# Two key units taken from the plain input with the first norm applied to their results, four score banks, and the later norms' rows made by TensorE

## The chip, the cores and the metric

The kernel runs on all 8 cores of one Trainium2 chip. Each core computes the shared front of the layer for all 512 tokens and the rest for its own 64 tokens. There is no exchange between the cores. The time is the device time of the slowest core, in microseconds.

## What is computed

One decoder layer for 512 tokens of width 1024, in float32. Cut to what matters:

```python
f1 = swiglu(modulate(x, sh1, sc1), ffn1_w_in, ffn1_w_out)
x  = layer_norm(ALPHA * x + 0.5 * g1 * f1, ln1_g, ln1_b)          # first norm
h  = modulate(x, sh2, sc2) @ w_mix_in
qa, kv_lat, qi, ki, wi, qb, kv6, gb, gm = split(h)                # kv6: kc, vc, ks, vs, kw, vw
ya = dsa_mixer(qa, kv_lat, qi, ki, wi, ...)                       # index logits pick 128 keys
yb = nsa_mixer(qb, kv6, gb, ...)                                  # compressed, selected, window
merged = sigmoid(gm_a) * (ya @ w_br_a) + sigmoid(gm_b) * (yb @ w_br_b)
x  = layer_norm(ALPHA * x + g2 * (merged @ w_mix_out), ln2_g, ln2_b)   # second norm
f2 = swiglu(modulate(x, sh3, sc3), ffn2_w_in, ffn2_w_out)
out = layer_norm(ALPHA * x + 0.5 * g3 * f2, ln3_g, ln3_b)              # last norm
```

## The kernel before

All weights come as a stream of 192 units of 128 x 1024 floats (512 KB each), in the order of `stream_units`. SyncE issues their loads in that order into `raw` slots: 12 at first, and further ones (`MORE_RAW`) where tiles of earlier stages are no longer needed. `buffers` works out which earlier unit each load has to wait for (`BEFORE`). SyncE stops at each such wait, so a later load can't overtake an earlier one.

The first half step and the key and value units work on all 512 tokens and are computed in a split form: ScalarE rounds a unit to `w_hi`, VectorE (GpSimd for four of them, `POOL_LO`) makes the rest `w_lo`, and TensorE does three products per chunk of 128 rows (L523 to L525), hi by hi, hi by lo and lo by hi. There are three pairs of `w_hi` and `w_lo`, so ScalarE can split a unit only when the unit three places ahead of it is done. The input is split in the same way into `u_hi` and `u_lo`. Units that concern only the core's own 64 tokens (`own_unit`, `own_pair`, L546) use plain fp32.

The order on each engine is written by hand, as one list of instructions with waits on semaphores.

- **Output units of the first half step** (`("out", 2, c)`, c from 0 to 7): TensorE makes chunk c of the result in bank 4 or 5, VectorE adds the residual (L1296, `z_done`), ScalarE squares (L969, `sq_done`), VectorE adds up sums and squares (`tmp[4]`, `tmp[5]`). TensorE may start unit c + 2 when `z_done` of unit c is there.
- **First norm**: TensorE sums over the partitions into two banks of 128 x 512 (L602, L606), ScalarE and VectorE make mean, variance and `1 / std` at that width, GpSimd subtracts the mean per chunk (L454), VectorE multiplies (L1321), ScalarE applies scale and shift (L915) and rounds (`u_hi`), VectorE makes `u_lo` (L1223). TensorE's units `small` and `lat` (index key, `wi`, gates; latent) take each chunk as it comes (L617 to L619).
- **Keys and queries**: then `ks`, `qi`, `kc`, query pairs 0 and 1, `vc`, query pairs 2 and 3, `kw`, the four index logits (L659), gate units, `vs`, and so on. ScalarE moves each result out of its bank (`kv_copy`); ahead of each copy it rounds the next unit (`ahead`), for which that unit's load must have landed. `kv_copy("vc")` so waits for the load of `vw`. It stands after the swap of the index queries, the copy of `wi` and `kv_std`.
- **Attention**: 12 items of scores, in three banks (`bank[i % 3]`); `scores(p)` of a pair waits for `exp_done` of 2p - 1.
- **Second norm and last half step**: TensorE makes `rest` and two gate rows with `by_rows` (8 products with the identity as the moving tile, L814). The four rows with the gains and shifts of the later norms (`rows`) are loaded from memory by two DMAs of 512 KB that repeat each row over 64 partitions (L399). They stand in SyncE's list ahead of unit 155.

The units are named in the diff by the same names. [rows ...] of the prediction refer to the section of rows below.

Of the kernel before, what the change touches and what calls it, by code (L numbers as in the profile page):

```python
# [29 lines left out]
P = 128  # L30
S = 512
# [37 lines left out]
def stream_units():  # L69
# [25 lines left out]
for _u, _n in enumerate(NAMES):  # L95
# [4 lines left out]
POOL_LO = [U[("kv", n)] for n in ("kc", "vc", "vs", "vw")]  # L100
# [8 lines left out]
    "xa": (U[("kv", "small")] + RAW + 4, 4),  # L109
# [8 lines left out]
    "inputs": (156, 160, 164, 168, 172, 176, 180, 184, 64, 68),  # L118
    "sources": (112, 116, 120, 124),
    "tmp": (72, 76, 80, 84),  # L120
    "merged": (96,),
# [44 lines left out]
def decoder_layer(nc, x_t, c_row, w_ada_t, vecs, consts, rope_tab, small_w, ln_rows, stream, out):  # L166
    ctx = ExitStack()
    with ctx:
# [18 lines left out]
        causal_b = sb("causal_b", [P, S], BF16)  # L187
        wi = sb("wi", [T, NI])
# [18 lines left out]
        def at(name, kb, shape, dt=F32):  # L207
# [17 lines left out]
        roped = [at(f"roped{i}", 88 + 2 * i, [P, S]) for i in range(2)]  # L225
        kc = at("kc", 92, [P, S])
        vc = at("vc", 94, [P, S])
        cmp_in = [at(f"cmp_in{t}", 96 + 4 * t, [P, CL2, 2, CW]) for t in range(2)]
        strip = [at(f"strip{i}", 104 + 2 * i, [P, W]) for i in range(2)]
        us = at("us", 108, [P, DC, T])  # L230
        acc = at("acc", 110, [T, S])
        ki2 = at("ki2", 112, [P, S])
        kvl = at("kvl", 114, [P, S])
        kvsq = at("kvsq", 116, [P, S])
        v_t = [at(f"v_t{i}", 118 + 2 * i, [P, S]) for i in range(2)]
# [6 lines left out]
        ys = [at(f"ys{m}", 88 + m, [P, HC, T]) for m in range(2)]  # L242
        hid = at("hid", 92, [P, CHID])
        hid_k = at("hid_k", 94, [P, 2, 2 * CW])
        hid_v = at("hid_v", 94.5, [P, 2, 4, CW])
        kcmp = at("kcmp", 95.5, [P, 2 * CW])
        gates = [at("gate_b", 96, [P, W]), at("gate_a", 104, [P, W])]
# [13 lines left out]
        rows = at("rows", 88, [P, 4, W])  # L261
        gate_rows = at("gate_rows", 100, [P, 2, W])
        z = at("z", 108, [P, W])
        zsq = at("zsq", 110, [P, W])
# [29 lines left out]
        ub_ready, uh_ready, u_ready, t_ready, centred = (sem(n) for n in ("ub_ready", "uh_ready", "u_ready", "t_ready", "centred"))  # L294
# [3 lines left out]
        stats_done, mean_ready, mean2_ready, var_ready, std_ready = (  # L298
            sem(n) for n in ("stats_done", "mean_ready", "mean2_ready", "var_ready", "std_ready"))
# [19 lines left out]
        gates_ready = sem("gates_ready")  # L319

        m_gated, m_turned, m_ready = (sem(n) for n in ("m_gated", "m_turned", "m_ready"))
        rows_loaded, rest_made, rest_ready, gate_row_made, gate_row_ready = (
            sem(n) for n in ("rows_loaded", "rest_made", "rest_ready", "gate_row_made", "gate_row_ready"))
# [33 lines left out]
        KV_BANK = {"small": 0, "lat": 1, "ks": 6, "kc": 0, "vc": 1, "kw": 6, "vs": 3, "vw": 0}  # L357
# [7 lines left out]
        H_BANK = [bank[0], bank[2]]  # L365

# [3 lines left out]
        def _(sp):  # L370
            def load_unit(u):
                v = BEFORE[u]
                if u == MORE_RAW["hidden"][0]:

                    sp.wait_ge(units_done, U[("kv", "small")])
                    sp.dma_start(cs_tab[:, :, :], rope_tab).then_inc(rope_loaded, 16)
                if u == MORE_RAW["xa"][0]:

                    sp.wait_ge(t_ready, DC)
                    sp.wait_ge(ub_ready, 2 * DC)  # L380
                    sp.wait_ge(res_ready, 1)
# [1262 lines left out]
```

## Time and profile before

| | |
|---|---|
| median of 3 runs | 623.89 us (622.03 to 624.31) |
| profiled execution | 621.58 us |
| its span, slowest core (cores 612.9 to 619.7) | 619.7 us |
| TensorE busy | 571.3 us (92%) |
| VectorE busy | 337.1 us (54%) |
| ScalarE busy | 204.2 us (33%) |
| GpSimd busy | 42.8 us (7%) |
| moved by DMA | 143.67 MB, mean 232 GB/s |

The profile shows one execution on its slowest core. A row of a timeline gives the start, the duration, the engine and line, the operation with what it writes and reads, how many instructions of that kind follow each other, and in brackets how long the engine sat idle before it and what it waited for. A fp32 product of TensorE has two records; one of the split form has one. The granted clock (PEclk) is the share of TensorE's full clock of 2.4 GHz. Durations overlap a little, since a next instruction starts before the last one has ended.

### The profile page before, as it was taken

The numbers are of one execution on the slowest core, as the hardware profiler recorded it, in microseconds if no ns is written. First come the engines' busy times: TensorE is split into PE (matmuls) and PEld (weight loads), VectorE is DVE, ScalarE is ACT, GpSimd is POOL, SyncE is SP. The second block draws the span as 40 slices with busy tenths as digits, with TensorE's granted clock in tenths as the row PEclk, the third lists the DMA queues.
The fourth block names the chain that finished last, engine by engine and source line by source line (L and its number), as shares of the span: only waits on it lengthen the run. The fifth ranks groups of instructions, "written<-read, shape, count | busy, mean of one in ns | idle before, by whom it ended". The sixth has DMA issues, their size and how long they took to land.

```text
span 619.7 us, 6914 instructions; the slowest of 8 cores (612.9 to 619.7 us)
## 1 busy us (share of the span) xinstructions
PE 571.3 (92%) x2667; PEld 400.7 (65%) x2667; DVE 337.1 (54%) x526; ACT 204.2 (33%) x314; POOL 42.8 (7%) x46
## 2 busy tenths in 40 slices
PE   2998999999999999999999999299989989799995
PEld 0876788888888888888888787186545445333421
DVE  2767555656565556656556477855689382310002
ACT  3344553211232322122232335476224465321200
POOL 0000000000000000000000000843720000000000
PEclk9999999999999999999999999689979999989998
DMA  7999944754665666566476222336849999999992
GB/s 198 345 291 328 330 158 170 260 179 173 237 238 183 246 231 204 189 238 237 159 250 236 102 103 102 136 89 222 315 133 284 336 344 319 330 297 331 345 313 92
DMA packets 40228, 143.67 MB, mean 232 GB/s; under 512 B 4610, under 2 KB 4866, under 8 KB 40068
## 3 DMA queue, kind: packets, MB, share of 16 engines
q1 hardware_dynamic: 40196, 143.23, 68.5%
q8 instruction: 21, 0.34, 0.2%
q14 instruction: 11, 0.09, 0.1%
HBM read 142.95 MB, written 0.26 MB: 231 GB/s over the span
## 4 chain that ended last, share of the span: by engine, by line
PE 79%; DVE 4%; DMA 3%; ACT 3%; issue 2%; DVEq 0%; SPq 0%; ACTq 0%
PE bank L523 18%; PE bank L525 18%; PE bank L524 18%; PE bank L546 14%; DMA raw<-stream 3%; PE bank L689 1%; PE bank L759 1%; PE bank L777 1%; PE bank L738 1%; PE bank L617 1%; DVE xa L1321 1%; PE bank L618 1%; PE bank L557 1%; PE bank L619 1%; ACT w_hi L879 1%
## 5 line engine op out<-in xcount | busy, mean ns | idle before, releaser
L1174 DVE TENSOR_TENSOR w_lo<-raw,w_hi 128x1024 fp32r<-128x1024 f32 x71 | 86.8, 1225 | 122.2 <-ACT w_hi L879 122.2
L879 ACT ACTIVATE w_hi<-raw 128x1024 fp32r<-128x1024 f32 x75 | 79.1, 1057 | 186.7 <-PE bank L525 173.4
L523 PE MATMUL bank<-u_hi,w_hi 128*128 128x512 f32 x336 | 131.4, 391 | 0.7 <-ACT tmp L935 0.7
L524 PE MATMUL bank<-u_lo,w_hi 128*128 128x512 f32 x336 | 130.8, 389 | 0.0
L525 PE MATMUL bank<-u_hi,w_lo 128*128 128x512 f32 x336 | 130.7, 389 | 0.0
L1197 DVE SCALAR_TENSOR_TENSOR ada<-ada,c_act 128x1024 f32<-128x1024 f32 x72 | 86.3, 1218 | 7.1 <-ACT c_act L926 6.9
L523 PEld LDWEIGHTS bank<-u_hi,w_hi 128*128 128x128 f32 x336 | 63.0, 188 | 17.8 <-issue 3.6
L525 PEld LDWEIGHTS bank<-u_hi,w_lo 128*128 128x128 f32 x336 | 63.1, 188 | 13.2
L524 PEld LDWEIGHTS bank<-u_lo,w_hi 128*128 128x128 f32 x336 | 63.1, 188 | 12.9
L523 PE MATMUL bank<-h_hi,w_hi 128*128 128x512 f32 x176 | 69.1, 393 | 1.2 <-DVE h_lo L1254 1.1
L525 PE MATMUL bank<-h_hi,w_lo 128*128 128x512 f32 x176 | 68.5, 389 | 0.0
L524 PE MATMUL bank<-h_lo,w_hi 128*128 128x512 f32 x176 | 68.5, 389 | 0.0
L523 PEld LDWEIGHTS bank<-h_hi,w_hi 128*128 128x128 f32 x176 | 33.0, 188 | 10.0 <-DVE h_lo L1254 2.4
L525 PEld LDWEIGHTS bank<-h_hi,w_lo 128*128 128x128 f32 x176 | 33.0, 188 | 7.0
L524 PEld LDWEIGHTS bank<-h_lo,w_hi 128*128 128x128 f32 x176 | 33.0, 188 | 6.8
L454 POOL TENSOR_TENSOR xa<-xa,tmp 128x512 f32<-128x512 f32 x8 | 11.4, 1459 | 317.0 <-ACT tmp L879 317.0
L546 PE MATMUL bank<-raw,us 128*64 128x512 f32 (+1 forms) x124 | 33.1, 584 | 0.0
L573 PE MATMUL bank<-u_hi,w_hi 128*128 128x512 f32 x64 | 18.3, 432 | 12.1 <-ACT w_hi L879 12.1
L879 ACT ACTIVATE h_hi<-tmp 128x512 fp32r<-128x512 f32 x22 | 13.9, 633 | 37.6 <-DVE tmp L1250 37.6
L577 PE MATMUL bank<-u_lo,w_hi 128*128 128x512 f32 x64 | 25.4, 397 | 0.0
L578 PE MATMUL bank<-u_hi,w_lo 128*128 128x512 f32 x64 | 25.3, 395 | 0.0
L573 PEld LDWEIGHTS bank<-u_hi,w_hi 128*128 128x128 f32 x64 | 12.6, 205 | 18.3 <-ACT w_hi L879 15.8
(261 smaller groups left out, 625.2 us busy)
## 6 DMA issues: line engine op xcount, KB each, us to landing
raw<-stream SPq DMA_DIRECT2D x127, 512.0 KB, 8.2
ada<-w_ada_t SPq DMA_DIRECT2D x72, 512.0 KB, 5.6
raw_inputs<-stream SPq DMA_DIRECT2D x20, 512.0 KB, 17.4
raw_xa<-stream SPq DMA_DIRECT2D x16, 512.0 KB, 13.4
raw_hidden<-stream SPq DMA_DIRECT2D x12, 512.0 KB, 13.1
raw_sources<-stream SPq DMA_DIRECT2D x8, 512.0 KB, 17.6
raw_tmp<-stream SPq DMA_DIRECT2D x8, 512.0 KB, 14.4
xa<-x_t SPq DMA_DIRECT2D x8, 256.0 KB, 9.4
```

Of the source, the lines that this page charges most:

```text
L454: tt(xa[:, k, :], xa[:, k, :], tmp[2][:, :], ALU.subtract).then_inc(centred, 1)
L523: mm(psum[:, :], hi[:, w], x_hi[:, k, :], start=k == 0, stop=False)
L524: mm(psum[:, :], hi[:, w], x_lo[:, k, :], start=False, stop=False)
L525: last = mm(psum[:, :], lo[:, w], x_hi[:, k, :], start=False, stop=k == count - 1)
L546: last = mm(psum[rows_of(half), :w], x[:, k, :], raw[SLOT[u]][:, j * w:(j + 1) * w], start=k == 0, stop=k == chunks - 1)
L557: last = nc.tensor.transpose(to[:, c * P:(c + 1) * P], src[:, c * P:(c + 1) * P], ident)
L573: mm(bank[j][:, :], hi[:, cols[j]], u_hi[:, k, :], start=k == 0, stop=False)
L577: mm(bank[j][:, :], hi[:, cols[j]], u_lo[:, k, :], start=False, stop=False)
L578: last = mm(bank[j][:, :], lo[:, cols[j]], u_hi[:, k, :], start=False, stop=k == DC - 1)
L879: return nc.scalar.activation(to, of, ACT.Copy, scale=scale)
L1174: tt(lo[:, :], raw[SLOT[u]][:, :], hi[:, :].bitcast(F32), ALU.subtract).then_inc(lo_ready, 1)
L1197: nc.vector.scalar_tensor_tensor(out=w, in0=w, scalar=1.0, in1=c_act[:, :], op0=ALU.mult, op1=ALU.mult, accum_out=mod[:, a:a + 1]).then_in ...
```

## The change

1. **The first two key units.** `small` and `lat` are now multiplied with the plain residual times the modulation's scale (`u_hi`, `u_lo` made chunk by chunk during the output units), and not with the normed input. The norm is applied to their results: `result * rstd - (mean * rstd) * column sums`, plus the shift's product (`uncentre`, `norm_cols`). The column sums are made by TensorE in 16 products of two columns after the fourth output unit (`cols_done`).
2. **The statistics** are made with the tokens on the partitions: 16 products of one column (`token_sums`), four small steps, and two products with a diagonal (`spread`) that bring `rstd` and `mean * rstd` back to 128 x 512. VectorE multiplies and subtracts per chunk; GpSimd does no part of it.
3. **Order.** The normed input goes to tiles of its own (`k_hi`, `k_lo`); `ks` and `kc` take each chunk as it comes. `kc` is ahead of `qi`, `vc` ahead of query pairs 0 and 1, `kw` ahead of pairs 2 and 3. VectorE, not GpSimd, makes `w_lo` of `kc` and `vc`. `kv_copy("vc")` stands right after `kv_copy("kc")`. Tiles change places, and the slots `xa` open five units later in the stream.
4. **Attention** uses four banks for its scores (`S_BANK`). The second gate is first copied out of its bank (`gate_read`), its sigmoid is done in place later.
5. **The later norms' rows** are made by TensorE with `by_rows` (`norm_row`) and copied by ScalarE (`row_copy`). The two DMAs are gone.

```diff
@@ stream_units and slots
-    names += [("kv", "ks")] + [("qi", i) for i in range(2)]
-    names += [("kv", "kc")] + [(n, i) for i in range(2) for n in ("qb", "qa")]
-    names += [("kv", "vc")] + [(n, i) for i in range(2, 4) for n in ("qb", "qa")]
-    names += [("kv", "kw")] + [("gm", 1, i, s) for i in range(2) for s in range(2)]
+    names += [("kv", "ks"), ("kv", "kc")] + [("qi", i) for i in range(2)]
+    names += [("kv", "vc")] + [(n, i) for i in range(2) for n in ("qb", "qa")]
+    names += [("kv", "kw")] + [(n, i) for i in range(2, 4) for n in ("qb", "qa")]
+    names += [("gm", 1, i, s) for i in range(2) for s in range(2)]
-POOL_LO = [U[("kv", n)] for n in ("kc", "vc", "vs", "vw")]
+POOL_LO = [U[("kv", n)] for n in ("vs", "vw")]
-    "xa": (U[("kv", "small")] + RAW + 4, 4),
+    "xa": (U[("kv", "small")] + RAW + 9, 4),
@@ sync
-                    for s in range(2):
-                        sp.dma_start(rows[rows_of(s), :, :], ln_rows[s].partition_broadcast(T)).then_inc(rows_loaded, 16)
@@ tensor
+                    if g == 2 and c == 3:
+                        for i, u in enumerate((U[("kv", "small")], U[("kv", "lat")])):
+                            wait_raw(pe, u)
+                            for k in range(DC):
+                                last = mm(bank[3][:, 2 * i:2 * i + 2], raw[SLOT[u]][:, k * P:(k + 1) * P], aff[:, 0:2, k], start=k == 0, stop=k == DC - 1)
+                            last.then_inc(cols_done, 1)
+            for k in range(DC):
+                pe.wait_ge(u_ready, DC + k + 1)
+                for n in ("small", "lat"):
+                    key_chunk(U[("kv", n)], bank[KV_BANK[n]], u_hi, u_lo, k)
+                if k == 0:
+                    ...
+                    token_sums(0, (tmp[4][:, :], xa[:, DC - 1, :]))
+                    ...
+                    token_sums(1, (tmp[5][:, :], tmp[6 + (DC - 1) % 2][:, :])).then_inc(stats_done, 1)
+                if k in (3, 4):
+                    spread(k - 3)
+            for k in range(DC + 1):
+                if k < DC:
+                    pe.wait_ge(u_ready, 2 * DC + k + 1)
+                    key_chunk(U[("kv", "ks")], bank[KV_BANK["ks"]], k_hi, k_lo, k)
+                if k:
+                    key_chunk(U[("kv", "kc")], bank[KV_BANK["kc"]], k_hi, k_lo, k - 1)
@@ tensor, after qi
+            pe.wait_ge(kv_evac, KV_NTH["lat"])
+            kv_unit("vc")
@@ tensor, scores
-                    pe.wait_ge(exp_done, 2 * p - 1)
+                    pe.wait_ge(exp_done, 2 * p - 2)
@@ scalar, per output unit c of the last group, after the Square
+                        copy(tmp[c % 2][:, :], xa[:, c, :], aff[:, 0, c:c + 1]).then_inc(ub_ready, 1)
+                        act.wait_ge(ub_ready, DC + c + 1)
+                        copy(u_hi[:, c, :], tmp[c % 2][:, :]).then_inc(uh_ready, 1)
@@ scalar
             kv_copy("kc")
+            kv_copy("vc")
             act.wait_ge(strip_turned, 1)
             ...
-            kv_copy("vc")
             kv_copy("kw")
@@ vector
+            def plain_lo(c):
+                dve.wait_ge(uh_ready, DC + c + 1)
+                tt(u_lo[:, c, :], tmp[c % 2][:, :], u_hi[:, c, :].bitcast(F32), ALU.subtract).then_inc(u_ready, 1)
+            for k in range(DC):
+                if k and k + 1 < DC:
+                    scale_chunk(k + 1)
+                dve.wait_ge(scaled, k + 1)
+                tt(xa[:, k, :], xa[:, k, :], bank[2][:, :], ALU.subtract).then_inc(t_ready, 1)
                 if k >= 2:
-                    input_lo(1, k - 2)
+                    input_lo(2, k - 2)
+                if k == 4:
+                    lo_until(U[("kv", "kc")])
+            def uncentre(i, name, first, to):
+                dve.wait_ge(units_done, U[("kv", name)] + 1)
+                step(tt(first, bank[KV_BANK[name]][:, :], tmp[2][:, :], ALU.mult))
+                nc.vector.scalar_tensor_tensor(out=to, in0=tmp[3][:, :], scalar=norm_cols[:, i, 0:1], in1=first,
+                                               op0=ALU.mult, op1=ALU.subtract).then_inc(uncentred, 1)
+            lo_until(U[("kv", "vc")])
+            dve.wait_ge(spread_read, 2)
+            uncentre(0, "small", tmp[4][:, :], tmp[5][:, :])
+            uncentre(1, "lat", kvsq[:, :], kvl[:, :])
```

## Rows read from the trace of the kernel before

**Rows 1.** The page: span, DMA share in 40 slices, one row of DMA issues.

```profile
span 619.7 us, 6914 instructions; the slowest of 8 cores (612.9 to 619.7 us)
...
DMA  7999944754665666566476222336849999999992
...
cs_tab<-rope_tab SPq DMA_DIRECT2D x1, 512.0 KB, 4.8
```

**Rows 2.** The chain that ended last: start us, us, what, xrecords.

```profile
385.36 1.83 PE bank L602 x4
...
451.12 2.44 PE bank L659 x4
453.56 5.40 PE bank L546 x16
...
464.67 3.58 PE bank L546 x16
...
490.57 0.45 PE bank L713 x4
...
526.53 1.77 PE bank L814 x32
...
542.16 10.50 PE bank L546 x40
```

**Rows 3.** TensorE's timeline, first norm, attention and tail.

```profile
400.87 0.77 PE L617 MATMUL bank<-u_hi,w_hi 128*128 128x512 f32 x1 [11.96 <-DVE u_lo L1223]
...
496.05 1.09 PE L738 MATMUL bank<-roped,q_f 64*64 64x512 f32 x8 [1.38 <-ACT tmp L1081]
...
503.46 1.09 PE L738 MATMUL bank<-roped,q_f 64*64 64x512 f32 x8 [0.92 <-ACT tmp L1081]
...
597.58 1.93 PE L546 MATMUL bank<-raw_tmp,hs 128*64 128x512 f32 x6 [0.36 <-DMA raw_tmp<-stream]
...
604.61 7.50 PE L546 MATMUL bank<-raw,hs 128*64 128x512 f32 x22 [0.39 <-DMA raw<-stream]
```

**Rows 4.** Windows: stretch, us, busy by engine, PEclk, DMA share, GB/s.

```profile
401.00:420.00 19.00, 19.00 (x74) 15.25 (x76) 12.31 (x16) 12.00 (x21) 9.52 (x7) 0.87 0.35 106
...
545.00:550.00 5.00, 5.00 (x24) 1.63 (x22) 0.00 (x0) 0.02 (x1) 0.00 (x0) 0.91 1.02 186
550.00:555.00 5.00, 5.00 (x28) 1.74 (x26) 0.80 (x2) 0.98 (x2) 0.00 (x0) 1.00 0.99 335
```

**Rows 5.** VectorE's timeline, output units and first norm.

```profile
378.46 1.23 DVE L1174 TENSOR_TENSOR w_lo<-raw,w_hi 128x1024 fp32r<-128x1024 f32 x1 [0.73 <-ACT w_hi L879]
379.61 0.74 DVE L1296 SCALAR_TENSOR_TENSOR xa<-bank,mod,xa 128x512 f32<-128x512 f32 x1
...
394.44 4.60 DVE L1321 TENSOR_TENSOR xa<-xa,tmp 128x512 f32<-128x512 f32 x3
...
402.38 0.68 DVE L1223 TENSOR_TENSOR u_lo<-tmp,u_hi 128x512 fp32r<-128x512 f32 x1
402.98 0.68 DVE L1321 TENSOR_TENSOR xa<-xa,tmp 128x512 f32<-128x512 f32 x1
```

**Rows 6.** ScalarE's timeline, output units, first norm, keys.

```profile
377.30 1.06 ACT L879 ACTIVATE w_hi<-raw 128x1024 fp32r<-128x1024 f32 x1 [0.36 <-PE bank L525]
...
397.40 0.81 ACT L915 ACTIVATE tmp<-xa,aff 128x512 f32<-128x512 f32 x1 [0.86 <-DVE xa L1321]
398.12 0.61 ACT L879 ACTIVATE u_hi<-tmp 128x512 fp32r<-128x512 f32 x1
...
428.45 2.98 ACT L879 ACTIVATE tmp<-bank 128x512 f32<-128x512 f32 x5
...
441.95 1.06 ACT L879 ACTIVATE w_hi<-raw 128x1024 fp32r<-128x1024 f32 x1 [8.61 <-DMA raw<-stream]
```

**Rows 7.** SyncE's queue: loads ahead of and with `vw`, and the row loads.

```profile
430.79 3.39 SPq L406 DMA_DIRECT2D raw<-stream  x5
...
528.75 1.89 SPq L399 DMA_DIRECT2D rows<-ln_rows  x2
```

More of the change, by code:

```diff
@@ L609, in _ @@
-            pair = [U[("kv", "small")], U[("kv", "lat")]]
-            for u in pair:
-                wait_lo(pe, u)
+                    if g == 2 and c == 3:
[4 more added lines that the diff above has]
+                            last.then_inc(cols_done, 1)
@@ new lines, in token_sums, with spread @@
+            def token_sums(n, parts_of):
+                for t in range(KT):
+                    for i, of in enumerate(parts_of):
+                        last = mm(bank[6][:, n * KT + t:n * KT + t + 1], of[:, t * P:(t + 1) * P], ones_d[:, :1], start=i == 0, stop=i == 1)
+                return last
+            def spread(n):
+                pe.wait_ge(diag_ready, n + 1)
+                mm(bank[(7, 2)[n]][:, :], ones_d[:, :], tmp[2 + n][:, :], start=True, stop=True).then_inc(spread_done, 1)
@@ L661, in _ @@
             gate_pair(1, 1)
-            pe.wait_ge(kv_std, 1)
+            pe.wait_ge(kv_evac, KV_NTH["kc"])
             kv_unit("vs")
@@ L839, in _ @@
             own_norm_stats(0)
+            norm_row(1)
+            norm_row(2)
             pe.wait_ge(own_normed, 1)
@@ L1132, in _, with row_copy @@
             copy(gate_rows[:, 1, :], bank[3][:, :]).then_inc(gate_row_ready, 1)
+            def row_copy(n):
+                act.wait_ge(row_made, n + 1)
+                copy(norm_rows[:, n, :], (bank[7], bank[2], bank[1], bank[3])[n][:, :]).then_inc(rows_ready, 1)
+            for n in range(3):
+                row_copy(n)
             def gated(s):
@@ new lines, in _ @@
+                    if g == 2 and c == 5:
+                        dve.wait_ge(cols_done, 2)
+                        nc.vector.tensor_copy(norm_cols[:, :, :], bank[3][:, :4].rearrange("p (u n) -> p u n", u=2))
+            plain_lo(DC - 2)
+            dve.wait_ge(stats_done, 1)
+            mean, sq, var, std, rstd = (ln_s[:, n, :] for n in (0, 1, 3, 4, 5))
+            step(nc.vector.tensor_copy(mean, bank[6][:, :KT]))
+            step(tt(sq, mean, mean, ALU.mult))
+            step(tt(var, bank[6][:, KT:2 * KT], sq, ALU.subtract))
@@ new lines, in _ @@
+            nc.vector.tensor_scalar(var, var, 0.0, EPS, ALU.max, ALU.add).then_inc(var_ready, 1)
+            plain_lo(DC - 1)
+            dve.wait_ge(std_ready, 1)
+            step(nc.vector.reciprocal(rstd, std))
+            mark(tt(mean, mean, rstd, ALU.mult))
+            for n, of in enumerate((rstd, mean)):
+                if n:
+                    hold()
+                nc.vector.scalar_tensor_tensor(out=tmp[2 + n][:, :].rearrange("p (t q) -> p t q", t=KT), in0=of.unsqueeze(2).to_broadcast([P, KT, P]),
+                                               scalar=float(D), in1=ident.unsqueeze(1).to_broadcast([P, KT, P]),
+                                               op0=ALU.mult, op1=ALU.mult).then_inc(diag_ready, 1)
```

276 lines of the change are left out of this document (147 added, 129 removed).

## The prediction

> **What bounds the kernel now.** I read first the page with its 40 slices [rows 1], then the chain that ended last [rows 2], then TensorE's timeline for the places where it waits [rows 3], then the windows [rows 4], and last the timelines of VectorE, ScalarE and SyncE around the change [rows 5 to 7]. TensorE is busy 571.3 of 619.7 us, so only its idle places, its slow places and the work put onto it can move the end. There are five such places. (1) The first norm: TensorE waits 11.96 us for the first `u_lo` [rows 3], and 401:420 then runs at a granted clock of 0.87 [rows 4]; 48 products of 0.227 us take some 12.8 us there and not 10.9, so 1.9 us more are lost. (2) The index logits: copies of `kw` on ScalarE hold the first Relu; the last two logits start at 451.12 and the gate units at 453.56, where 16 records cost 5.40 us and not the 3.58 that the same 16 cost later [rows 2]. (3) Attention, with waits of 1.38, 1.70 and 0.92 us [rows 3]. (4) The second norm, after which 40 records take 10.50 us and not 40/16 x 3.58 = 8.95 [rows 2]. (5) The last units, with four waits for weights of 0.36 to 0.44 us, 1.6 in all [rows 3]. The DMA line shows nines from about 480 us to 604 [rows 1], so the tail is near both bounds.
>
> **The output group of the first half step (up to 385.2).** Two things are added. TensorE gets 16 products of 2 columns after the fourth output unit, in fp32, so 32 records. The nearest row is 4 records of 64 columns in 0.45 us, 0.11 each [rows 2]: 3.6 us, all on the path, since TensorE has no gap here. Bounds: 1.8 (0.055 a record, as in the 32 of 1.77 us with 64-wide weights [rows 2]) and 6. The Trainium skill, TensorE: Matmul & The Clock Gate, section Back-to-back issue gap, puts 1 to 64 columns at about 60 cycles, 25 ns at 2.4 GHz; by it the 32 would cost 0.8 us as an estimate and the sum would be up to 2.8 us lower, but these rows show four times that.
> ScalarE gets two passes per chunk (scaled copy, rounded copy) and VectorE one subtraction. That closes a loop between them: `w_hi` to `w_lo` start 1.16, to the residual 1.15, to the Square 0.77 (0.74 and the semaphore) [rows 5, 6], to the scaled copy 0.55, to the rounded one 0.72 [rows 6], to the next `w_hi` 0.54: 4.89 us, against 4.08 for a unit of 18 products. A residual ends 3.05 after its `w_hi` starts, and the unit two later needs that bank, so there is 0.9 us of slack, and 0.81 is lost per chunk. The 3.6 us of new products let the loop catch up. Worked through unit by unit TensorE isn't stalled (last unit done at 388.8), but the last residual ends at 392.5 and, with the table load ahead of it, the last Square at 393.6 and not 387.3.
>
> **The first norm.** Removed: two wide sums, the wide mean and variance, the wide reciprocal (3.35 us) and POOL's eight subtractions, beside which VectorE's first three took 4.60 us [rows 5]. TensorE starts chunk 0 of `small` and `lat` at once (1.4 us), waits 2.2 for the last residual, makes 16 token sums (32 records, 3.6 us) to 396.2, then chunks 1 to 3 to 400.3. Beside those lie four [128, 4] steps, the root, the reciprocal and two diagonals, done at 399.8. `spread(0)` costs 0.91 (a 512-column fp32 product, as in the 4 records of 1.83 us [rows 2]): VectorE starts `scale_chunk` at 401.3. It then has 24 passes, 0.60 apart as at 402.38 and 402.98 [rows 5] (I take 0.61), so 14.6, plus `kc`'s `w_lo` 1.15, the wait for `spread(1)` 1.0, and 0.9 at the end where ScalarE's two passes per chunk are not covered: the last `k_lo` at 419.0, against about 411.4 for the last `u_lo` before. Meanwhile TensorE has finished `small` and `lat` at 407.6 and is one unit pair richer: it waits 2.2 for `kc`'s `w_lo` (issued behind chunk 4) and ends `ks` and `kc` at 421.6, `qi` at 423.5. Before, it had the same five units at 427.4. So 3.9 us are ahead here: 12 idle become 4.4, the slow clock is avoided, and 3.6 + 1.8 are paid.
>
> **What that gain runs into.** `vc` waits for `kv_evac` of `lat`. VectorE still has `w_lo` of `vc` (its `w_hi` comes behind ScalarE's two spread copies: 421.1, 422.3) and four passes of `uncentre` (425.1); ScalarE then needs an Identity, copies, swaps, an Identity, a Square: 427.4. TensorE waits 3.9 us and the gain is gone. Then `vc` 5.45, turns and mean square 1.55, query pairs 0 and 1 3.58: 438.0.
> Now the moved `kv_copy("vc")`. It is ahead of the swap of the index queries, of `kv_std` and of `kw`'s copies on ScalarE, and it holds `w_hi` of `vw`. ScalarE already waits 8.61 us for that load before, to 441.95 [rows 6], but there with those three behind it already done. The load is the 98th of the stream, and by the slot list it now goes out when `qa` 1 is done, at 438.0; SyncE issued the same five loads between 430.79 and 434.18 before [rows 7], and the last had landed by 441.95, some 8 us after it left; a load alone took 4.8 [rows 1]. Now they leave over a longer time: bounds 4.8 and 8.3, taken 7.3: 445.3. Behind it `w_hi` 1.0, `vc` 0.5, swap 1.1, `wi` and root 0.7, five `kw` copies 3.0 (as the five of 2.98 [rows 6]), Relu 0.6: 452.2 against 451.1. So `kw`'s product placed earlier on TensorE doesn't help: gate units start at +1.1. For the lower clock after the 3.9 us wait, 1.8 at most (5.40 - 3.58), I take 0.9: **front +2.0**. Bounds: -4 (the load at once, ScalarE free when `kw` is done at 443.5: first Relu at 447.2) and +6 (0.69 per VectorE pass, +1.9, both clock losses whole, products 6 us).
> Other moved loads: the `xa` slots open after `res`, now behind `us` on POOL, near 421 and not 411, but five units later in the stream; the gate units read them at 454, so that is covered by 20 us.
>
> **Attention.** The fourth bank removes at most the waits of 1.38 and 0.92 [rows 3]; the first lies beside VectorE's factors, which don't come earlier, and the 1.70 is `cmp_t`. The new gate copy (0.6) lies before the first exponentials, and their table load follows it. **-0.4**, bounds -2.3 and +0.6.
> **Rows made by TensorE.** Eight products cost 0.89 (1.77 for 16 [rows 2]). Three of the four lie in the 4.5 us wait of the second norm, the fourth is on the path: **+0.9** (to 1.5). With that wait filled by 2.7 us the clock may hold: of 10.50 - 8.95 = 1.55 I take **-1.0**, bounds 0 and -1.6.
> **The two row loads removed.** They are issued at 528.75 [rows 7]; 545:550 moves 186 GB/s against 335 after it [rows 4]. 1.05 MB at 335 are 3.1 us, the lost rate 149 x 5 / 335 = 2.2: 5.3 us of transfer. But TensorE waits only 1.6 in the tail, so **-1.6**. This is the point where most of a real saving is hidden: transfers lose 5.3 us, the end can gain 1.6 unless TensorE itself comes earlier.
>
> **Sum.** +2.0 - 0.4 + 0.9 - 1.0 - 1.6 = -0.1. The profiled execution took 621.58 us (span 619.7 and 1.9 around it); so 621.5. The median shown is 2.3 above it: 623.8.
>
> **Rivals.** A: the front gain stays. For it: 14 us of idle and slow clock are visibly there, and every loss above is on ScalarE or SyncE. If the `vw` load comes with 4.8 us and ScalarE's chain is 2 us shorter, or the wait for `kv_evac` is short, the front is -2 to -4, and the transfers leave room for it: -4 - 2.1 = -6.1, 617.7. Against: the load can't be issued before `qa` 1. Chance 0.36. B: slower. One mechanism: VectorE's 24 passes bound the first norm and TensorE, fed at 1.9 us per chunk against 1.36, falls to the lower clock. Each us by which the last `k_lo` comes after 419 goes whole into the Relu. It decides from 422.5 on: 0.69 per pass gives 420.9, ScalarE's `w_hi` in chunk 4 and the 1.8 of clock the rest: front +6, sum +3.9 to +5, 628. Chance 0.26. C: the row loads bound the tail more than the waits show: -5.3 in all; it needs TensorE earlier too and so is part of A. Forecast (gain given back at `vw` and `kv_evac`): 0.38.
> 0.5% is 3.1 us, about what a measurement of this kernel can tell from no change. Faster are A, same the forecast, slower B. The likeliest one's own range is 620.7 to 626.9; with both signs the range is 616 to 629.
>
> **What would show it.** Right: 32 short records of about 3.6 us after the fourth output unit; last Square about 5 us behind the last unit; VectorE's passes 0.61 apart with the last `k_lo` near 419; a wait of some 4 us ahead of `vc`; ScalarE idle 8 us or more before `w_hi` of `vw`, with `kw` done 5 us before its copies; gate units near 455; no wait for weights after 590. Wrong: `vw` landed before 441, `kw` copied as it ends, gate units before 451 (A), or a clock under 0.8 in 405:430 (B).

## The result and the profile after

The kernel after takes 626.65 us (median of 10, 624.84 at the least), the kernel before beside it 622.32: a ratio of 1.0073, 95% interval 1.0042 to 1.0104. It is slower, by 4.3 us; the forecast was no change. The profiled executions took 624.84 and 621.58 us. In some executions of any kernel one die runs throughout at a lower granted clock and takes some per cent longer; such executions are not compared, and where nearly all were like that (e6, and e9 to e16) only single cores and the stretch up to attention are read, and the ratios of these runs (e6 0.9952, 0.9888 to 1.0016; e9 1.0041, 0.997 to 1.0111; e11 0.997, 0.968 to 1.026; e12 0.9936, 0.9898 to 0.9974) carry no argument.

The page's slices after the change, whose DMA row answers to that of [rows 1]:

```profile
PEclk9999999999999999999999988799969999999998
DMA  7999945955676677566685322512958999999993
```

Below, times of two kernels are laid side by side from an anchor, the start of VectorE's first memset ahead of the third output group (355.79 before, 355.70 after), since what lies ahead of it is the same and shifts by some us between executions. Each number is the start of a row, minus the anchor, on core 0 ("out end": the end of the last output record; "tail": first `out2` product to the last statistics).

```
                    out end  last logits  attention  hid2   out2   tail  last statistics
before                 29.6         95.3      137.3  186.4  229.6  29.1  258.7
after                  33.5        103.9      144.4  194.3  236.7  25.5  262.3
```

So on core 0 the front costs 8.5 us up to the logits and 7.2 up to attention, attention adds 0.8, the second norm with the rows gives back 0.8 and the tail 3.6: +3.6. One core alone can be early or late by up to 3 us through the granted clock: attention starts 134.3 to 137.6 behind the anchor on the eight cores before (median 136.4) and 144.0 to 147.1 after (median 145.6), which makes the front +9.2 by the medians. A difference of one or two us in this table means something only where all cores are named.

The end itself hangs on the last load of weights. The chain that ended last before the change, for comparison with the one after it further down:

```profile
591.64 18.49 DMA raw<-stream
...
610.17 1.95 PE bank L546 x6
...
614.52 0.57 PE bank L837 x2
```

The last load lands at 610.13, 254.3 behind the anchor, and the last statistics start 4.4 us later. After, it lands at 613.58 (257.9) and the statistics again start 4.4 us later. It is 4.4 us on every core of both kernels. The 150th load of the stream lands 182.0 behind the anchor before and 190.1 after, so the late front pushed the stream back by 8.1 us, and without the two row loads the stream won back 4.5 by its end: again +3.6.

Now the places. TensorE in the output group and the first norm:

```profile
368.97 3.63 PE L597 MATMUL bank<-aff,raw 128*128 128x2 f32 x32
...
392.47 0.35 PE L604 MATMUL bank<-ones_d,tmp 128*128 128x1 f32 x2 [1.95 <-DVE xa L1357]
394.25 3.15 PE L604 MATMUL bank<-ones_d,tmp 128*128 128x1 f32 x16
...
412.58 0.50 PE L617 MATMUL bank<-k_hi,w_hi 128*128 128x512 f32 x1 [0.83 <-DVE k_lo L1279]
416.12 0.80 PE L617 MATMUL bank<-k_hi,w_hi 128*128 128x512 f32 x1 [2.56 <-DVE w_lo L1229]
...
430.83 0.50 PE L519 MATMUL bank<-k_hi,w_hi 128*128 128x512 f32 x1 [0.27 <-ACT kvsq L1044]
```

The 11.96 us of [rows 3] are gone; 1.95, 0.83, 2.56 and 0.27 are left. But the windows (as in [rows 4]: us, busy of PE, PEld, DVE, ACT, POOL, granted clock, DMA share, GB/s) show what else TensorE does:

```profile
389.00:397.00 8.00, 6.05 (x38) 5.50 (x37) 3.86 (x6) 6.07 (x9) 0.00 (x0) 0.86 0.88 261
397.00:404.00 7.00, 7.00 (x23) 5.52 (x23) 3.84 (x10) 0.20 (x1) 0.00 (x0) 0.68 0.27 82
404.00:416.00 12.00, 8.72 (x34) 5.73 (x32) 9.81 (x16) 6.96 (x10) 0.00 (x0) 0.97 0.02 7
416.00:424.00 8.00, 7.88 (x23) 6.26 (x24) 6.25 (x11) 6.27 (x11) 0.94 (x1) 0.62 0.22 66
...
447.00:462.00 15.00, 8.38 (x28) 2.00 (x28) 6.67 (x7) 7.37 (x15) 10.25 (x13) 0.80 0.74 258
```

Behind the waits of 1.95 and 2.56 us the granted clock falls (windows of 0.68 and 0.62), and the products come 0.43 us apart, the lower of the two levels (1.2 GHz), instead of 0.227 (2.4 GHz); behind those of 0.83 and 0.27 it does not. The second half of the token sums takes 3.15 us for 16 records, and chunks 1 to 3 run slowly ahead of `spread(0)`; so VectorE, which has the diagonals ready, waits for it. VectorE (as [rows 5]):

```profile
404.50 1.29 DVE L1395 TENSOR_TENSOR xa<-xa,bank 128x512 f32<-128x512 f32 x2 [3.10 <-PE bank L610]
406.75 0.69 DVE L1406 TENSOR_TENSOR xa<-xa,bank 128x512 f32<-128x512 f32 x1 [0.95 <-PE bank L610]
...
414.84 1.22 DVE L1229 TENSOR_TENSOR w_lo<-raw,w_hi 128x1024 fp32r<-128x1024 f32 x1 [0.52 <-ACT w_hi L917]
...
421.69 1.29 DVE L1279 TENSOR_TENSOR k_lo<-tmp,k_hi 128x512 fp32r<-128x512 f32 x2 [0.53 <-ACT k_hi L917]
```

SyncE and ScalarE around the load of `vw` (as [rows 7] and [rows 6]):

```profile
431.04 2.26 SPq L412 DMA_DIRECT2D raw_xa<-stream  x4
433.35 10.12 SPq L412 DMA_DIRECT2D raw<-stream  x6
```

```profile
438.18 2.98 ACT L917 ACTIVATE tmp<-bank 128x512 f32<-128x512 f32 x5
452.42 1.06 ACT L917 ACTIVATE w_hi<-raw 128x1024 fp32r<-128x1024 f32 x1 [11.26 <-issue]
453.50 0.60 ACT L917 ACTIVATE vc<-bank 128x512 f32<-128x512 f32 x1
454.12 1.11 ACT L917 ACTIVATE q_turn<-bank 32x128 f32<-32x128 f32 x4
455.26 0.17 ACT L917 ACTIVATE wi<-bank 64x4 f32<-64x4 f32 x1
455.33 0.67 ACT L1071 ACTIVATE kvsq<-bank,eps 128x512 f32<-128x512 f32 x1
455.90 2.98 ACT L917 ACTIVATE tmp<-bank 128x512 f32<-128x512 f32 x5
458.90 1.07 ACT L1077 ACTIVATE tmp<-bank 64x512 f32<-64x512 f32 x2
```

The load of `vw` is the fifth of the six: it leaves at 442.08, when `qa` 1 is done, and lands at 452.35. ScalarE stands for 11.26 us with `vc` (done at 436.6) and `kw` (done at 447.4) waiting behind that one rounding. The chain that ended last shows how the Relu passes it on, and what the rows and the tail give back (as [rows 2]):

```profile
459.55 2.44 PE bank L679 x4
461.99 4.08 PE bank L542 x16
...
547.08 1.90 PE bank L835 x32
549.38 0.61 DVE us L1588 x2
550.03 7.09 PE bank L542 x32
557.12 0.87 PE bank L835 x16
558.00 1.72 PE bank L542 x8
...
596.01 17.57 DMA raw<-stream
613.63 1.94 PE bank L542 x6
```

The gate units start at 461.99 against 453.56. The 40 products of the first strip of `hid2` take 7.09 + 1.72 + the row's 0.87 where before they took 10.50. The load issued at 596.01 is the one that sets the end.

### The profile page after: what moved, and what is told of

Same layout as the page of the kernel before. It is cut to its first block, busy times and chain, and to the rows that moved or that the text cites. A ratio compares the mean times of both kernels' runs of the same rounds, so it can differ in the third digit from the quotient of the medians.

```text
span 623.0 us, 7206 instructions; the slowest of 8 cores (619.3 to 623.0 us)
## 1 busy us (share of the span) xinstructions
PE 582.7 (94%) x2791; PEld 413.7 (66%) x2791; DVE 339.7 (55%) x554; ACT 216.2 (35%) x335; POOL 26.1 (4%) x36
## 4 chain that ended last, share of the span: by engine, by line
PE 75%; DVE 5%; ACT 5%; issue 3%; DMA 3%; SPq 0%; DVEq 0%; ACTq 0%
PE bank L519 17%; PE bank L520 17%; PE bank L521 17%; PE bank L542 13%; DMA raw<-stream 3%; ACT w_hi L917 2%; PE bank L709 1%; PE bank L780 1%; PE bank L798 1%; PE bank L759 1%; PE bank L597 1%; PE bank L835 1%; PE bank L679 1%; PE bank L604 1%; PE bank L553 1%
## 5 line engine op out<-in xcount | busy, mean ns | idle before, releaser
L1229 DVE TENSOR_TENSOR w_lo<-raw,w_hi 128x1024 fp32r<-128x1024 f32 x74 | 90.6, 1227 | 128.3 <-ACT w_hi L917 128.2
L519 PE MATMUL bank<-u_hi,w_hi 128*128 128x512 f32 x288 | 112.1, 389 | 0.7 <-ACT tmp L978 0.7
L520 PE MATMUL bank<-u_lo,w_hi 128*128 128x512 f32 x288 | 112.0, 389 | 0.0
L521 PE MATMUL bank<-u_hi,w_lo 128*128 128x512 f32 x288 | 112.0, 389 | 0.0
L519 PEld LDWEIGHTS bank<-u_hi,w_hi 128*128 128x128 f32 x288 | 54.1, 188 | 12.4 <-ACT tmp L978 1.2
L521 PEld LDWEIGHTS bank<-u_hi,w_lo 128*128 128x128 f32 x288 | 54.1, 188 | 11.3
L520 PEld LDWEIGHTS bank<-u_lo,w_hi 128*128 128x128 f32 x288 | 54.1, 188 | 11.1
L521 PEld LDWEIGHTS bank<-h_hi,w_lo 128*128 128x128 f32 x176 | 33.5, 190 | 7.2
L569 PE MATMUL bank<-u_hi,w_hi 128*128 128x512 f32 x64 | 18.3, 432 | 11.5 <-ACT w_hi L917 11.5
L573 PE MATMUL bank<-u_lo,w_hi 128*128 128x512 f32 x64 | 25.2, 394 | 0.0
L574 PE MATMUL bank<-u_hi,w_lo 128*128 128x512 f32 x64 | 25.2, 393 | 0.0
L569 PEld LDWEIGHTS bank<-u_hi,w_hi 128*128 128x128 f32 x64 | 12.6, 205 | 17.7 <-ACT w_hi L917 15.2
L1598 DVE TENSOR_TENSOR hs<-bank,sg 128x256 f32<-128x256 f32 (+1 forms) x6 | 2.4, 403 | 37.6 <-ACT sg L1193 37.6
```

Of the source, the lines that this page charges most:

```text
L519: mm(psum[:, :], hi[:, w], x_hi[:, k, :], start=k == 0, stop=False)
L520: mm(psum[:, :], hi[:, w], x_lo[:, k, :], start=False, stop=False)
L521: last = mm(psum[:, :], lo[:, w], x_hi[:, k, :], start=False, stop=k == count - 1)
L569: mm(bank[j][:, :], hi[:, cols[j]], u_hi[:, k, :], start=k == 0, stop=False)
L573: mm(bank[j][:, :], hi[:, cols[j]], u_lo[:, k, :], start=False, stop=False)
L574: last = mm(bank[j][:, :], lo[:, cols[j]], u_hi[:, k, :], start=False, stop=k == DC - 1)
```

## The experiments

All ratios are to the kernel before in the same runs; differences to the kernel after are between medians of different runs. The edit of e1 ("late split") is also in e6 to e8, e10, e11, e13, e14 and e17. The table is as above (core 0; e11 core 7); cells left empty are not read.

```
                    out end  last logits  attention  hid2   out2   tail  last statistics
e1  late split         35.1         98.5      137.7  187.3  229.7  23.2  252.9
e2  vc back            33.5        100.6      142.8  193.7  236.1  23.9  260.0
e3  rows only          29.5         95.1      134.3  183.4  225.8  24.5  250.4
e4  banks only         29.6         95.7      137.8  188.9  231.4  27.2  258.5
e5  Relus first        29.5         92.9      132.1  181.2  223.6  24.8  248.4
e6  kc early           35.0         98.5      137.7  187.5
e7  three mends        35.0         93.6      132.8  181.0  223.4  24.6  248.0
e8  columns out        32.7         97.8      137.0  187.9  230.3  23.7  254.0
e10 loop opened        33.2         93.7      132.9  183.7  226.1  22.0  248.1
e11 e7 with e10        33.2         90.9      130.1  179.9
e16 loads out          29.5         94.8      134.0  184.9  228.4  22.0  250.5
e17 e11 again          34.8         92.5      131.7  182.8  225.2  22.0  247.2
e18 e5 again           29.5         93.2      132.4  181.5  223.9  24.4  248.3
```

**e1, the rounding of `vw` taken out of the way.**

```diff
 def kv_copy(name):
-    ahead(u)
+    if name not in ("vc", "kw"): ahead(u)
 ...                                       # behind the four Relus
+ahead(U[("kv", "vc")])
 kv_copy("vs")
```

> The kernel after, but ScalarE's rounded copy of vw's weights stands behind the four Relus, ahead of the copy of vs, and no longer inside the copies of vc and kw. Theory (order on ScalarE): in the kernel after, vc's and kw's copies, the swap, the root and so the first Relu at 458.92 all queue behind a load that lands at 452.35. Without it vc is copied when its product ends, the swap and root are done by 440, kw (done 447.3) is copied by 450.5, the first Relu ends near 451 and the gate units start near 453.5 instead of 461.99: 8 us earlier. The whole kernel gains 4 to 8 us over the kernel after (less if the last transfers become the bound): 618.5 to 622.5, a ratio of 0.993 to 1.000 to the kernel before. Rival (the first norm: slow clock and VectorE's passes are what costs): the gate units start less than 2 us earlier and the time stays at 624 to 627. Second rival (w_hi of vw then comes too late for the unit vw): a new wait of some us ahead of vw at about 480.

Measured: 618.42 us, ratio 0.9932 (0.9915 to 0.9950), 8.2 us below the kernel after. ScalarE on core 0:

```profile
441.13 0.60 ACT L917 ACTIVATE vc<-bank 128x512 f32<-128x512 f32 x1
...
448.86 3.00 ACT L917 ACTIVATE tmp<-bank 128x512 f32<-128x512 f32 x5 [5.24 <-PE bank L521]
453.44 1.07 ACT L1078 ACTIVATE tmp<-bank 64x512 f32<-64x512 f32 x2 [1.59 <-PE bank L679]
...
458.31 1.04 ACT L917 ACTIVATE w_hi<-raw 128x1024 fp32r<-128x1024 f32 x1
```

`kw` is copied when it is done, and nothing waits for `vw` later. On core 0 the logits come 5.4 us earlier and attention 6.7, less than the 8 I expected, since this core's output group ends 1.6 later than in `after`; by the medians of the eight cores attention comes 7.9 earlier (137.7 against 145.6). The order on ScalarE alone made the change slower instead of faster. Attention still starts 0.4 behind the kernel before on core 0 and 1.3 by the medians: with this one order mended, the front gains nothing.

**e2, only `vc` put back.**

```diff
 kv_copy("kc")
-kv_copy("vc")
 ...                                       # swap, small copy, kv_std
+kv_copy("vc")
 kv_copy("kw")
```

> The kernel after, with only kv_copy of vc put back to where the kernel before has it, behind the swap of the index queries, the small copy and kv_std, ahead of kw's copies. The load of vw still gates vc and kw, so by the theory (the load's landing at 452.35 is the anchor) only what stood behind it and now stands ahead of it is saved: the swap 1.1, small copy and root 0.7, so the first Relu 1.8 earlier, gate units at 460.2, whole kernel 624.9. Rival (the move of vc itself is the cause, not the load): the gate units go back to about 454 and the kernel to 619.

Measured: 624.34 us, 1.0038 (1.0019 to 1.0058), 2.3 below the kernel after; the logits 3.2 earlier in the trace. The load is the cause, the place of `vc` a quarter of it.

**e3, the rows by TensorE on the kernel before** (part 5 of the change alone).

```diff
-for s in range(2): sp.dma_start(rows[rows_of(s), :, :], ln_rows[s].partition_broadcast(T)).then_inc(rows_loaded, 16)
+norm_row(0) ... norm_row(3)               # TensorE, as in the kernel after
+row_copy(0) ... row_copy(3)               # ScalarE
```

> The kernel before, with only the four rows of the later norms made by TensorE and the two row loads gone. My prediction's terms: +0.9 on the path, -1.0 of clock behind the second norm, -1.6 of waits for weights in the tail: -1.7, a ratio of 0.997. Theory from the kernel after's trace: its tail (out2 units to the last product) is 20.9 us long against 24.5, so records that look busy hid waits for weights; then it is -3.6 to -5 in all: 617.5 to 619, ratio 0.992 to 0.995. If the row loads' own 5.3 us of transfer bound the tail whole: -5.4.

Measured: 617.02 us, 0.9911 (0.9894 to 0.9928), by the ratio -5.5 us and not -1.7. (In the table core 0 gains 8.3, of which 3.0 are there before attention, where the two kernels are the same: that part is the clock of this core.) From `hid2` on: strip 0 takes 9.6 us and not 10.4, the tail 24.5 and not 29.1. From the 150th load to the last the stream takes 65.3 to 67.2 us on the eight cores, against 69.7 to 73.2 before.

**e9 and e16, the loads left out, with a constant in the rows' place.**

```diff
-sp.dma_start(rows[rows_of(s), :, :], ln_rows[s].partition_broadcast(T)).then_inc(rows_loaded, 16)
+nc.gpsimd.memset(rows[:, 2 * s:2 * s + 2, :], 0.5).then_inc(rows_loaded, 16)
```

> The kernel before with the two row loads left out and nothing made in their place: POOL fills the four rows with a constant at the same point, so the output uses wrong rows. It prices the loads alone, which e3 changes together with TensorE's rows. Prediction's term: -1.6 us, the waits for weights that the profile shows in the tail (ratio 0.9974). Theory since e3 (the stream is late by the loads' own transfer and the waits are hidden inside records): -4 to -5.5 us, ratio 0.991 to 0.9935; from the first out2 product to the last statistics the tail shrinks from 29.1 to about 24.5 us.

> The kernel of e9 again (row loads left out, rows filled with a constant), for its time. Prediction's term -1.6 (0.9974); by e9's undisturbed cores the tail is 22.2 to 23.0 us long and not 29.1, so -4.5 to -6.5 us, ratio 0.9895 to 0.993.

On cores 6 and 7 of e9 the tails are 22.2 and 23.0 us. In the profiled execution of e16 they are 22.0 to 22.5, and the longest span is 613.0 us against 619.7 [rows 1], so -6.7; that is one execution of each kernel, and neither e9 nor e16 has a ratio that confirms it. The last units of e16 and of e3, beside the 22 records in 7.50 us of [rows 3]:

```profile
595.63 5.74 PE L548 MATMUL bank<-raw,hs 128*64 128x512 f32 x25
```

```profile
598.37 4.64 PE L544 MATMUL bank<-raw,hs 128*64 128x512 f32 x14 [0.47 <-DMA raw<-stream]
```

25 records in 5.74 us is TensorE's pace, 0.23 a record. By that, 22 are 5.1 and not 7.50: 2.4 us of waiting for weights stood inside one row that counts as busy. The tail before (29.1 us on core 0, 26.1 to 30.6 by core) is on core 0 29.1 - 22.0 = 7.1 us longer than its work, and the rows show 1.6 of it as idle.

**e4, the four score banks on the kernel before** (part 4 alone).

```diff
-pe.wait_ge(exp_done, 2 * p - 1)
+pe.wait_ge(exp_done, 2 * p - 2)
-mm(bank[(2 * p + g) % 3] ...
+mm(S_BANK[(2 * p + g) % 4] ...
 ...                                       # ScalarE, ahead of the first exponentials
+copy(gates[0][:, :], bank[7][:, :]).then_inc(gate_read, 1)
```

> The kernel before, with only the fourth score bank (gate product copied out of it to SBUF, its Sigmoid later). Prediction's term: -0.4 us, bounds -2.3 and +0.6. Theory from the kernel after's trace, where attention and what is behind it took 0.8 us more: +0.8 or nothing. Either way within 0.3% of the kernel before; the trace tells which: the stretch from the first score product to the branch units is 26.8 us long in the kernel before, 26.4 by the prediction, 27.6 by the rival.

Measured: 622.30 us, 1.0008 (0.9992 to 1.0023): nothing. In the trace the wait of 1.38 is down to 0.32 and that of 0.92 is gone, but the one for `cmp_t` has grown from 1.70 to 2.73. ScalarE's row with the gate's copy, and TensorE's with that wait:

```profile
490.57 0.60 ACT L881 ACTIVATE gate_b<-bank 128x512 f32<-128x512 f32 x1 [0.97 <-PE bank L547]
491.18 1.28 ACT L1076 ACT_TABLE_LOAD   x1
```

```profile
497.21 1.09 PE L761 MATMUL bank<-con,tmp 128*128 128x128 f32 x4 [2.73 <-ACT cmp_t L881]
```

The gate's copy is not what makes it grow. TensorE goes on behind `cmp_t` 6.42 or 6.43 us after the first scores on the eight cores of the kernel before and 6.53 or 6.54 in e4: ScalarE and VectorE need that long whatever the number of banks, and the time saved ahead of it becomes one longer wait there. The copy's share is at most the 0.12 between the two.

From the first scores to the first product with the merged branches (`ms`) it is 36.3 us on all eight cores of the kernel before, and in e4 35.4 on two cores, 37.0 on three and 38.0 on three. (My expectation's 26.8 for the stretch to the branch units was misread; the rows give 26.4.) The two that gain keep the full clock, and their 0.9 is the wait of 0.92 that is gone. The windows of core 2, and of core 0:

```profile
490.00:520.00 30.00, 26.96 (x251) 14.56 (x251) 17.88 (x53) 20.63 (x49) 0.00 (x0) 1.00 1.00 334
```

```profile
490.00:520.00 30.00, 26.80 (x238) 14.80 (x237) 18.06 (x53) 18.75 (x43) 0.00 (x0) 0.89 1.01 326
```

The time doesn't show it, since the stream sets the end: on core 0 TensorE comes to the tail 1.8 us later than before and the tail is 1.9 us shorter (27.2 against 29.1), with the last load landing at 254.1 and 254.3 behind the anchor.

**e5, `kw` behind the Relus, on e3.**

```diff
-kv_copy("kw")                             # ScalarE
 for h in range(NI): ...                   # the four Relus
+kv_copy("kw")
-rotate_key("kw", roped[1][:, :])          # VectorE
 ...                                       # the adds behind the four Relus
+rotate_key("kw", roped[1][:, :])
```

> The run with only the rows (e3), and in addition kw's five copies on ScalarE and its rotation on VectorE moved behind the four Relus, ahead of vs. Theory: in the kernel before the last logits wait 2.70 us for a Relu that queues behind these copies, and the granted clock then falls on some cores. Without it the gate units start 2.7 us earlier and at the full clock, up to 1.8 more. Since transfers rest around there (DMA share 0.4 in 444:458) and slots come free earlier too, the end moves by as much: 612.5 to 614.5, a ratio of 0.984 to 0.988. Rival: the stream of weights already bounds the tail of e3 (24.5 us against 23.2 at the least seen) and the gain is at most 1 us: 616 to 617.

Measured: 0.9836 (0.974 to 0.993), 611.64 us at the least; e18, the same kernel again, has 0.9843 (0.9820 to 0.9865). The rival (a gain of 1 us at most over e3) is out. The 2.70 us wait of the last logits is 0.67, and the gate units keep their pace:

```profile
448.23 1.55 PE L657 MATMUL bank<-ki,q_i 64*64 64x512 f32 x4 [0.67 <-ACT tmp L1047]
449.71 3.65 PE L544 MATMUL bank<-raw_xa,us 128*64 128x512 f32 x16
```

**e6, `kc` one chunk earlier, on e1.**

```diff
-if p and k == 4:  ahead(U[("kv", "small")])
+if p and k == 3:  ahead(U[("kv", "small")])
-if k == 4: lo_until(U[("kv", "kc")])
+if k == 3: lo_until(U[("kv", "kc")])
```

> The run with the late split (e1), and kc's rounding on ScalarE and its remainder on VectorE one chunk earlier (behind chunk 3, not 4). Theory (my prediction's: the front is given back at the wait for kv_evac of lat): TensorE's 2.6 us wait for kc's remainder shrinks by 1 to 2 us and the slow clock behind it with it, but vc still starts when lat is evacuated, 432.3 in e1: the wait there grows from 1.5 to about 4 and the time stays within 0.7 us of e1: 618 to 619. Rival (TensorE's own idle and slow places in the first norm are the cost): 2.5 us or more faster than e1: 616 or less.

The lowest execution is 618.91, against 617.78 in e1. On core 0 the last logits are at 98.5 and attention at 137.7, both as in e1 to 0.1 us, and over the eight cores attention starts at 137.7 to 139.4 (e1: 136.1 to 139.3). TensorE's 2.56 us wait for `kc` is 0.3 to 0.8 there, and on cores 0 and 1 a wait of 2.7 for `lat` stands behind it instead. So the shorter wait alone is worth nothing.

**e7, three mends of the first norm, on e6.**

```diff
-if k == 0: token_sums(...)
+if k == 1: token_sums(...)
-lo_until(U[("kv", "vc")])
 uncentre(0, ...); uncentre(1, ...)
+lo_until(U[("kv", "vc")])
```

> The run with kc earlier (e6), and in addition the token sums behind chunk 1 and not chunk 0, and the two uncentre steps on VectorE ahead of vc's remainder. Theory: the evacuation of lat ends 2.8 us earlier by the order on VectorE, and VectorE's first scale starts 1 to 3 us earlier because the sums end earlier and the first spread finds TensorE at its full clock. vc starts 3 to 5 us earlier than in e1 and the time is 613.5 to 616, a ratio of 0.986 to 0.990. Rival (stream or later waits take it): not over 1 us faster than e1, 617.5 to 618.5.

Measured: 0.9824 (0.9776 to 0.9871), the lowest execution 613.63. The kernel before had 624.52 at the least in these runs, so the ratio flatters: against the 622.20 of e1's runs 613.63 is 0.986. Logits and attention come 4.9 us earlier than in e1 on core 0, attention 3.4 by the medians.

**e8, 28 of the 32 column records left out, on e1** (the column sums are then wrong).

```diff
-for k in range(DC): last = mm(bank[3][:, 2 * i:2 * i + 2], ..., start=k == 0, stop=k == DC - 1)
+for k in range(1): last = mm(bank[3][:, 2 * i:2 * i + 2], ..., start=True, stop=True)
```

> The run with the late split (e1), but of the 16 two-column products after the fourth output unit only 2 (4 records of 32). Left out: 14 of the 16 partial sums, so small and lat are uncentred with wrong columns. My prediction put 3.6 us of them on the path, but also a loop of 4.8 us a chunk between ScalarE and VectorE against 4.1 of TensorE's unit, into which they fall. If they are on the path: 3.2 us faster than e1, 615.2. If the loop sets the last residual anyway (theory): TensorE waits 2 to 3 us more at the output units and for the last residual, and the time stays within 1 us of e1: 617.5 to 618.5.

Measured: 0.9904 (0.9851 to 0.9957), 616.01 at the least, against e1's 617.78. TensorE now waits for a residual at each unit, 4.82 apart, and for the last one as long as e1 does (1.95):

```profile
374.06 0.50 PE L519 MATMUL bank<-h_hi,w_hi 128*128 128x512 f32 x1 [0.40 <-DVE xa L1359]
...
378.88 0.50 PE L519 MATMUL bank<-h_hi,w_hi 128*128 128x512 f32 x1 [0.44 <-DVE xa L1359]
...
383.69 0.50 PE L519 MATMUL bank<-h_hi,w_hi 128*128 128x512 f32 x1 [0.40 <-DVE xa L1359]
```

The group ends at 32.7 behind the anchor on all eight cores, 3.1 later than before with almost no columns. `after` and e1 end it at 33.5, 35.1 or 36.7 by core, so the columns are worth 0.8 us, and 1.6 or 3.2 more where the clock falls behind them. Attention starts at 137.0 by the medians, 0.7 earlier than in e1.

**e10, the loop opened, on e1.**

```diff
 act.wait_ge(z_done, 2 * DC + c + 1)       # ahead of this wait:
+if c: plain_hi(c - 1)                     # scaled and rounded copy of the chunk before
 nc.scalar.activation(tmp[6 + c % 2], xa[:, c, :], ACT.Square)
-copy(tmp[c % 2], xa[:, c, :], aff[:, 0, c:c + 1]) ...; copy(u_hi[:, c, :], tmp[c % 2]) ...
```

> The run with the late split (e1), and ScalarE makes the scaled and the rounded copy of a chunk one chunk later, between the next w_hi and the next Square, so that they no longer hold the w_hi after. It opens the loop of 4.8 us a chunk. Theory: the output group then is TensorE's own time plus the columns, 29.6 + 3.5 = 33.1 behind the anchor against 33.5 or 35.1, and the last Square comes about 1 us earlier: within 1.5 us of e1, 617 to 618.5. Rival (the loop is what costs the front): 3 us or more faster than e1, 615.5 or less.

There is no time to compare, but by the traces my bound of 1.5 us fell and the rival was right. On core 0 attention starts 4.8 us earlier than in e1, on core 7 1.6, and by the medians of the eight cores 3.2 (134.5). e13 ran the same kernel again, and its median is 134.5 too. TensorE waits 0.56 us for the last residual on every core, and not 1.94; the token sums then take 3.7 us on five of eight cores (six in e13) and 5.3 or more on the others, where e1 has 3.9 to 6.8. So the shorter wait makes the lower clock rarer; it doesn't rule it out.

**e11, e14 and e17, everything together; e12, e15 and e18, e5 again.**

> The run with the three mends of the first norm (e7) and the opened loop (e10) together. Expected from their traces: e7 has the attention start at 132.8 us behind the anchor, this run 131 to 132.5; since the tail of e7 still waits for the stream (24.6 against 22.5 to 23.2), 0 to 1.5 us faster than e7: a ratio of 0.981 to 0.986 to the kernel before.

> The kernel of e11 and e14 again, for undisturbed times. On the least disturbed core of e14 the last statistics come 244.4 us behind the anchor, against 246.8 to 248.4 in e5 and e15: 609 to 612 us, a ratio of 0.979 to 0.984 to the kernel before.

> The kernel of e5, e12 and e15 again, beside e17 on one chip: 611 to 613.5, a ratio of 0.982 to 0.987, and 0.5 to 2.5 us slower than e17. If both are bound by the stream of weights, they are within 0.5 us.

Measured: e17 611.56 us, 0.9853 (0.9824 to 0.9882); e18 611.31 us, 0.9843 (0.9820 to 0.9865). Both beat the kernel before by 1.5%, and they are equal: e17 missed the 0.979 to 0.984 that I expected and the lead of 0.5 to 2.5 us over e18. (e14 and e15 are the same two kernels, e12 is e18's; they say no more.) On core 0 e17 has attention 0.7 us earlier than e18, loses 1.9 in attention (38.2 against 36.3, four banks against three) and has the shorter tail. Whether the new front with three banks would be faster was not tried.

## Why the prediction was wrong, step by step

- **Output group: right in place and size, wrong in cause.** 32 records took 3.63 us (3.6) and the group ended at 389.0 (388.8). But "all on the path" fails: e8 shows that the loop alone delays the group by 3.1. And the loop's lateness at the last residual, which I had as 2.2 us of waiting, costs more than the wait: e10 and e13 start attention 3.2 earlier by the medians. By the Trainium skill, TensorE: Matmul & The Clock Gate, section Back-to-back issue gap, the 32 would take 0.8 us as an estimate; the row with 3.63 decides.
- **First norm: "the slow clock is avoided" is the first step that failed.** Waits of 1.95 and 2.56 us are short against 11.96, yet the clock fell behind both. The sums took 4.8 us and not 3.6, chunks 1 to 3 took 6.2 (397.26 to 403.45) and not 4.1, and `spread(0)` stood behind them: VectorE began at 404.50 and not 401.3. The 24 passes, 0.60 apart, were right and the wait for `kc` nearly (2.56 for 2.2), but behind that wait 13 products ran at the lower clock, which I had not counted. The last `k_lo` ended at 423.0 (419.0), `ks` and `kc` at 428.6 (421.6) and `lat` was evacuated at 430.8 (427.4). TensorE waited there 0.27 us and not 3.9, since it was late itself.
- **The load of `vw`: the mechanism was right, its size was not.** It left at 442.08 and not at 438.0, since `qa` 1 was done 3.7 late by the line above, and took 10.3 us and not 7.3 (above the upper bound of 8.3): seven loads had left in a burst from 429.7 to 433.8, the last of them landed only at 446.01, and three more left from 439.99 on. So it landed at 452.35 and not 445.3, 4.1 of the 7.1 inherited and 3.0 its own. Everything behind it ran as I had listed it, so the gate units started at +8.5, not +1.1 to +2.0. The bound of +6 for the front held neither at the logits nor at attention (+7.2). e1 confirms that it was this order.
- **Attention: the wrong sign.** +0.8 for -0.4, outside the bounds. I counted the removed wait of 1.38 as a possible gain; it only moved into the wait for `cmp_t`, which ends when ScalarE and VectorE are ready (6.54 us after the first scores, 6.42 before). And I put nothing for the clock, which the one wait of 2.73 us takes on six of eight cores, in `after` as in e4.
- **Rows on the path and the second norm's clock: right.** +0.9 and -1.0 were 0.87 and -1.7 (just beyond my bound of -1.6) in `after`: -0.8 together.
- **The row loads in the tail: -1.6 was mis-sized.** I took the idle times that the rows show as all the waiting there is, and TensorE as what sets the end. The tail was 7.1 us longer than its work, and the end is the last load plus 4.4 us. The transfer time itself was well sized: 5.3 forecast, 5.5 in e3's time, 6.7 in e16. Rival C had 5.3, and wrongly made it depend on TensorE being earlier. In `after` the stream wins back 4.5 between its 150th load and its last, from a start that the front had pushed back by 8.1; its tail is 3.6 shorter only because TensorE came 7.1 later to it, and it still waits there (25.5 against the 22.0 of e16), where I had "no wait for weights after 590".
- **Rival B (slower, 628) had the sign, nearly the time and one link of the mechanism.** Its sign, a clock under 0.8 in 405:430, was there (0.62 in 416:424), the last `k_lo` passed its mark of 422.5, and that lateness did reach the Relu, by way of `lat`, `vc`, `qa` 1 and the load. Its cause was not: the passes took 0.60 and not 0.69, and VectorE was late because it started late. That its 628 lies near the measured time is in part luck, since B had neither the 3.0 of the load nor the tail.

The sum, measured on core 0: +7.2 + 0.8 - 0.8 - 3.6 = +3.6 in the traces, +4.3 by the medians of the times.

## What to carry to other kernels

An engine that executes in order must not touch a transfer ahead of work that is ready: ask of every moved instruction which load the rounding or copy in front of it waits for, and when that load can leave at the earliest. Where transfers run without a pause to the end, a load that is taken out shortened this kernel by about its own transfer time (5.5 us for 5.3), and the idle times in the rows were no bound for it; look when the last load lands, and compare records with the pace of the same records elsewhere. A gain in waiting on TensorE counts only as far as the wait that ends last there, so change one order at a time: with the rows by TensorE in both, two calls moved by a few lines (e18) gave as much as the whole mended front with four banks (e17).

## What the hardware showed that I had not expected

- The same wait takes the clock on one core and not on another of one execution. The window around the last logits in the kernel before, with the same 2.70 us of waiting, on core 0 and on core 5:

```profile
444.00:458.00 14.00, 11.30 (x38) 4.68 (x38) 9.16 (x12) 5.20 (x9) 8.35 (x9) 0.76 0.42 155
```

```profile
444.00:458.00 14.00, 11.30 (x47) 5.61 (x47) 9.07 (x14) 5.21 (x9) 5.63 (x8) 1.00 0.61 207
```

  Attention starts 137.3 behind the anchor on core 0 and 134.3 on core 5. The Trainium skill, TensorE: Matmul & The Clock Gate, section What's actually happening, says that the same kernel shows a different number of slow products from run to run. The table agrees: the kernel before and e3, the same up to there, start attention at 137.3 and 134.3 on core 0. The rows above show it between the cores of one execution as well.
- The clock also fell behind work that left TensorE no idle time: the 32 two-column records. In e1 it was 0.79 on core 0 in the window that takes in their end and what followed, and the output group ended at 33.5, 35.1 or 36.7 behind the anchor, steps of 1.6 us, on different cores of one kernel. In e8, with 4 of the 32 records, it ended at 32.7 on all eight:

```profile
370.00:378.00 8.00, 8.00 (x41) 6.84 (x41) 5.47 (x8) 4.12 (x7) 0.00 (x0) 0.79 0.33 123
```
